# Feed-forwards: the high and low parts of x side by side, one product of 512 columns with the high weights

### What does this kernel compute?

```python
def swiglu(x, w_gate, w_up, w_down):
    return (jax.nn.silu(x @ w_gate) * (x @ w_up)) @ w_down

def swiglu_2(x, w_gu, w_down):
    gu = jnp.einsum('bsd,df->bsf', x, w_gu)
    g, u = gu[..., :D_FF], gu[..., D_FF:]
    return jnp.einsum('bsf,fd->bsd', jax.nn.silu(g) * u, w_down)
```

### Which lines change?

The high and low parts of x move into one buffer, so that the 256 columns of both lie side by side for each input tile. In the feed-forwards the product of the high weights with high x and the one with low x become one instruction of 512 columns, which fills a whole PSUM bank: the left half takes the products with high x, the right half the one of low x with the high weights. The low weights with high x are added to the left half as before. DVE adds the two halves of each bank (a reduction over a pair axis) into a buffer, ahead of silu for the gate tiles and ahead of the multiplication for the up tiles, and silu works in place on the summed gate. The gate tiles of a feed-forward's first step keep their three products, the low one now into the right half. Two other places that write the two parts of x only take the new layout.

```diff
 PER = {
     "step": {
         "weights_ready": 3, "staged": 2, "chunk_used": 3, "half_summed": 1, "gate_a": 1, "up_a": 1, "raw_a": 16, "raw_b": 16,
-        "raw_c": 16, "hi_ready": 3, "silu_done": 2, "dve_step": 2},
+        "raw_c": 16, "hi_ready": 3, "silu_done": 2, "gate_summed": 2, "dve_step": 4},
     "expert": {
         "front_ready": 11, "back_ready": 11, "down_ready": 11, "x_ready": 2, "staged": 11, "hidden_ready": 11,
         "sum_added": 2, "picked": 1, "y_copied": 1, "scatter_ready": 1, "down_used": 11, "gathered": 1,
...
         w_hi = sb("w_hi", [P, RING, 2048], F32R)
         w_lo = sb("w_lo", [P, RING, 2048], F32R)
         H = sb("H", [P, 2, D])
-        x_hi = sb("x_hi", [P, DT, T], F32R)
-        x_lo = sb("x_lo", [P, DT, T], F32R)
+        x_both = sb("x_both", [P, DT, 2, T], F32R)
+        x_hi, x_lo = x_both[:, :, 0, :], x_both[:, :, 1, :]
         k_hi = sb("k_hi", [P, 4, T], F32R)
         k_lo = sb("k_lo", [P, 4, T], F32R)
         stage = sb("stage", [P, 2, T])
...
                 mm(dst, w_lo[:, slot, w0:w0 + P], hi, start=False, stop=False, skip_group_check=True)
                 return mm(dst, w_hi[:, slot, w0:w0 + P], lo, start=False, stop=True, skip_group_check=True)
 
-            def first_tiles(dsts, slot, width=256, banks=1, shared=False):
-
+            def first_tiles(dsts, slot, width=256, banks=1, shared=False, lows=None):
+
+                lows = lows or dsts
                 if shared:
                     pe.wait_ge(s["x_ready"], n.due("x_ready"))
                 for k in range(DT):
...
                     if k % 2 == 0 and not (shared and k == 0):
                         pe.wait_ge(s["x_ready"], n.due("x_ready"))
                     ends = [mm(dst, w_hi[:, slot, k * width + u * P:k * width + (u + 1) * P], x_lo[:, k, :], start=False,
-                               stop=(k == DT - 1), skip_group_check=True) for u, dst in enumerate(dsts)]
+                               stop=(k == DT - 1), skip_group_check=True) for u, dst in enumerate(lows)]
                 return ends
 
             def col_tile(dst, slot, u, width=256, tokens=T):
 
                 for k in range(DT):
                     last = product(dst, slot, x_hi[:, k, 0:tokens], x_lo[:, k, 0:tokens], k * width + u * P, k == 0)
+                return last
+
+            def wide_tile(bank, slot, u):
+
+                for k in range(DT):
+                    w0 = k * 256 + u * P
+                    mm(PS[:, bank, :], w_hi[:, slot, w0:w0 + P], x_both[:, k, :, :].rearrange("p a n -> p (a n)"), start=(k == 0),
+                       stop=False, skip_group_check=True)
+                    last = mm(PS[:, bank, 0:T], w_lo[:, slot, w0:w0 + P], x_hi[:, k, :], start=False, stop=True,
+                              skip_group_check=True)
                 return last
 
             def c_chunk(c, tiles=2, width=256, fresh=False):
...
 
                 def first_step():
                     pe.wait_ge(s["weights_ready"], n.due("weights_ready"))
-                    gate_a, gate_b = first_tiles([PS[:, 4, 0:T], PS[:, 6, 0:T]], 0, banks=2)
+                    gate_a, gate_b = first_tiles([PS[:, 4, 0:T], PS[:, 6, 0:T]], 0, banks=2, lows=[PS[:, 4, T:], PS[:, 6, T:]])
                     gate_a.then_inc(s["gate_a"], n.one("gate_a"))
                     gate_b.then_inc(s["chunk_used"], n.one("chunk_used"))
                     zero_acc()
                     pe.wait_ge(s["weights_ready"], n.due("weights_ready"))
-                    col_tile(PS[:, 5, 0:T], 1, 0).then_inc(s["up_a"], n.one("up_a"))
-                    col_tile(PS[:, 7, 0:T], 1, 1).then_inc(s["chunk_used"], n.one("chunk_used"))
+                    wide_tile(5, 1, 0).then_inc(s["up_a"], n.one("up_a"))
+                    wide_tile(7, 1, 1).then_inc(s["chunk_used"], n.one("chunk_used"))
                     token_chunk(2, 0)
 
                 def step(turned=False):
                     pe.wait_ge(s["weights_ready"], n.due("weights_ready"))
-                    col_tile(PS[:, 4, 0:T], 0, 0).then_inc(s["gate_a"], n.one("gate_a"))
+                    wide_tile(4, 0, 0).then_inc(s["gate_a"], n.one("gate_a"))
                     pe.wait_ge(s["weights_ready"], n.due("weights_ready"))
-                    col_tile(PS[:, 5, 0:T], 1, 0).then_inc(s["up_a"], n.one("up_a"))
-                    col_tile(PS[:, 6, 0:T], 0, 1).then_inc(s["chunk_used"], n.one("chunk_used"))
+                    wide_tile(5, 1, 0).then_inc(s["up_a"], n.one("up_a"))
+                    wide_tile(6, 0, 1).then_inc(s["chunk_used"], n.one("chunk_used"))
                     if turned:
                         pe.wait_ge(s["s5c_ready"], n.due("s5c_ready"))
-                    col_tile(PS[:, 7, 0:T], 1, 1).then_inc(s["chunk_used"], n.one("chunk_used"))
+                    wide_tile(7, 1, 1).then_inc(s["chunk_used"], n.one("chunk_used"))
                     token_chunk(2, 0)
 
                 first_step()
...
             def ffn(parts={}):
 
                 def step(slots):
-                    act.wait_ge(s["gate_a"], n.due("gate_a"))
-                    fn(act_out[:, 0, :], PS[:, 4, 0:T], ACT.Silu).then_inc(s["silu_done"], n.one("silu_done"))
-                    wait_used(pos[0] + 1)
-                    fn(act_out[:, 1, :], PS[:, 6, 0:T], ACT.Silu).then_inc(s["silu_done"], n.one("silu_done"))
+                    for u in range(2):
+                        act.wait_ge(s["gate_summed"], n.due("gate_summed"))
+                        fn(act_out[:, u, :], act_out[:, u, :], ACT.Silu).then_inc(s["silu_done"], n.one("silu_done"))
                     for slot in range(slots):
                         convert(slot)
                     n.due("staged", 2)
...
                 tt(k_lo[:, k, 0:tokens], stage[:, k % 2, 0:tokens], k_hi[:, k, 0:tokens].bitcast(F32), SUB)\
                     .then_inc(s["staged"], n.one("staged"))
 
+            def halves(dst, bank):
+
+                return v.tensor_reduce(dst, PS[:, bank, :].rearrange("p (a n) -> p n a", a=2), AX_X, ADD)
+
             def ffn(parts={}):
 
                 def step(slots):
                     for u in range(2):
-                        dve.wait_ge(s["silu_done"], n.due("silu_done"))
+                        if u == 0:
+                            dve.wait_ge(s["gate_a"], n.due("gate_a"))
+                        else:
+                            wait_used(pos[0] + 1)
+                        halves(act_out[:, u, :], 4 + 2 * u)\
+                            .then_inc(s["gate_summed"], n.one("gate_summed"))
                         if u == 0:
                             dve.wait_ge(s["up_a"], n.due("up_a"))
                         else:
                             wait_used(pos[0] + 2)
-                        stage_k(u, lambda dst: tt(dst, act_out[:, u, :], PS[:, 5 + 2 * u, 0:T], MULT))
+                        then(halves(stage[:, u, :], 5 + 2 * u))
+                        dve.wait_ge(s["silu_done"], n.due("silu_done"))
+                        stage_k(u, lambda dst: tt(dst, act_out[:, u, :], stage[:, u, :], MULT))
                     for slot in range(slots):
                         convert(slot)
 
```

More of the change, by code:

```diff
@@ L367, in build @@
                  "gains_in prm_psum prm_ready setup_done h_ready half_summed rooted xh_ready x_ready gain_in weighed scaled_ready turned logit_ready "
-                 "gate_a up_a silu_done staged c_evicted tap_done silu_conv c_ready c_psum b_ready in_psum in_ready cv_ready "
+                 "gate_a up_a gate_summed silu_done staged c_evicted tap_done silu_conv c_ready c_psum b_ready in_psum in_ready cv_ready "
                  "local_psum local_masked damping_ready e_psum e_read turns_ready table_ready h5_ready y5_psum y5_done "
@@ L1522, in split_stream @@
                     act.wait_ge(s["turned"], n.due("turned"))
-                    fn(flat(x_hi[:, 2 * b:2 * b + 2, :]), PS[:, bank + b, :], ACT.Copy)\
+                    fn(x_hi[:, 2 * b:2 * b + 2, :], PS[:, bank + b, :].rearrange("p (k n) -> p k n", n=T), ACT.Copy)\
                         .then_inc(s["xh_ready"], n.one("xh_ready"))
@@ L2147, in split_stream @@
                     dve.wait_ge(s["xh_ready"], n.due("xh_ready"))
-                    tt(flat(x_lo[:, 2 * b:2 * b + 2, :]), PS[:, bank + b, :], flat(x_hi[:, 2 * b:2 * b + 2, :]).bitcast(F32), SUB)\
+                    tt(x_lo[:, 2 * b:2 * b + 2, :], PS[:, bank + b, :].rearrange("p (k n) -> p k n", n=T),
+                       x_hi[:, 2 * b:2 * b + 2, :].bitcast(F32), SUB)\
                         .then_inc(s["x_ready"], n.one("x_ready"))
```

### What did one profiled run look like?

One profiled execution on the slowest core, in us unless ns is written; L12 is line 12 of the kernel. 1 busy time (PEld: TensorE's weight loads), 2 busy tenths in 40 slices (PEclk: granted clock), 3 DMA queues, 4 the chain that ended last, 5 costly groups with the idle time before them and its releaser, 6 DMA issues.

```text
span 3065.1 us, 52178 instructions
## 1 busy us (share of the span) xinstructions
PE 2938.5 (96%) x20867; PEld 2629.9 (86%) x20867; DVE 2190.8 (71%) x2535; ACT 1711.2 (56%) x1984; POOL 205.5 (7%) x146
## 2 busy tenths in 40 slices
PE   8999899999999998999999999998899999999997
PEld 7999898989989998989899989997677787778776
DVE  5769977665567699766655555556588888888887
ACT  4447676344453476763444444443476677666765
POOL 0240113000001501130000000000000000000000
PEclk9999999999999999999999999999999999999999
DMA  7545352546555543525456445553099999999995
GB/s 213 187 152 146 111 152 97 175 144 205 178 172 165 178 132 102 161 97 172 150 193 200 157 151 179 177 188 115 33 365 363 326 342 350 327 325 343 349 326 195
DMA packets 488732, 619.85 MB, mean 202 GB/s; under 512 B 34689, under 2 KB 439059, under 8 KB 488595
## 3 DMA queue, kind: packets, MB, share of 16 engines
q1 hardware_dynamic: 488595, 617.91, 61.4%
HBM read 616.81 MB, written 1.05 MB: 202 GB/s over the span
## 4 chain that ended last, share of the span: by engine, by line
PE 79%; DVE 12%; ACT 4%; issue 3%; DMA 1%; SPq 1%; DVEq 0%; ACTq 0%
PE PS L1130 13%; PE PS L626 12%; PE PS L628 12%; PE PS L627 12%; PE PS L700 11%; PE PS L1155 3%; DVE w_lo L1696 3%; PE PS L1157 3%; PE PS L1156 3%; ACT w_hi L1230 1%; ACT w_hi L1628 1%; PE PS L1165 1%; PE PS L1107 1%; PE PS L639 1%; PE PS L641 1%
## 5 line engine op out<-in xcount | busy, mean ns | idle before, releaser
L1696 DVE TENSOR_TENSOR w_lo<-raw,w_hi 128x2048 fp32r<-128x2048 f32 x313 | 730.1, 2349 | 272.7 <-ACT w_hi L1230 271.5
L626 PE MATMUL PS<-x_hi,w_hi 128*128 128x256 f32 x3200 | 913.9, 286 | 3.7 <-DVE w_lo L1696 3.7
L627 PE MATMUL PS<-x_hi,w_lo 128*128 128x256 f32 x3200 | 907.6, 284 | 0.0
L628 PE MATMUL PS<-x_lo,w_hi 128*128 128x256 f32 x3200 | 907.4, 284 | 0.0
L1230 ACT ACTIVATE w_hi<-raw 128x2048 fp32r<-128x2048 f32 x313 | 598.5, 1913 | 414.3 <-PE PS L700 245.5
L626 PEld LDWEIGHTS PS<-x_hi,w_hi 128*128 128x128 f32 x3200 | 615.9, 192 | 11.7 <-issue 4.2
L627 PEld LDWEIGHTS PS<-x_hi,w_lo 128*128 128x128 f32 x3200 | 616.0, 192 | 1.9
L628 PEld LDWEIGHTS PS<-x_lo,w_hi 128*128 128x128 f32 x3200 | 615.9, 192 | 0.0
L1130 PE MATMUL PS<-w_hi,x_hi 128*128 128x512 f32 x704 | 285.1, 405 | 4.9 <-DVE stage L2344 4.2
L1130 PE MATMUL PS<-w_lo,x_hi 128*128 128x512 f32 x704 | 276.3, 392 | 0.0
L1130 PE MATMUL PS<-w_hi,x_lo 128*128 128x512 f32 x704 | 275.2, 391 | 0.0
(11 more groups left out here) (420 smaller groups left out, 4829.7 us busy)
## 6 DMA issues: line engine op xcount, KB each, us to landing
XC<-in_w_gu_moe_dram SPq DMA_DIRECT2D x176, 512.0 KB, 9.2
raw<-in_w_gu_moe_dram SPq DMA_DIRECT2D x132, 512.0 KB, 8.4
raw<-in_w_in_dram SPq DMA_DIRECT2D x64, 1024.0 KB, 5.7
raw<-in_ffn_w_gate_dram SPq DMA_DIRECT2D x44, 1024.0 KB, 5.4
raw<-in_ffn_w_up_dram SPq DMA_DIRECT2D x44, 1024.0 KB, 6.7
raw<-in_ffn_w_down_dram SPq DMA_DIRECT2D x44, 1024.0 KB, 5.1
raw<-in_w_down_moe_dram SPq DMA_DIRECT2D x32, 1024.0 KB, 10.3
G<-in_w_down_moe_dram SPq DMA_DIRECT2D x32, 1024.0 KB, 9.9
```

Of the source, the lines that this page charges most:

```text
L626: mm(dst, w_hi[:, slot, w0:w0 + P], hi, start=start, stop=False, skip_group_check=True)
L627: mm(dst, w_lo[:, slot, w0:w0 + P], hi, start=False, stop=False, skip_group_check=True)
L628: return mm(dst, w_hi[:, slot, w0:w0 + P], lo, start=False, stop=True, skip_group_check=True)
L1696: tt(w_lo[:, slot, :], raw[:, slot, :], w_hi[:, slot, :].bitcast(F32), SUB)\
```

### What were the times without the change?

| what | value |
|---|---|
| time, median of 3 runs | 3060.51 us (3060.46 to 3062.27) |
| span of the profiled execution | 3065.1 us |
| granted TensorE clock, mean | 0.987 |
| TensorE products busy | 2938.5 us (96%) |
| DVE busy | 2190.8 us (71%) |
| ScalarE busy | 1711.2 us (56%) |
| GpSimd busy | 205.5 us (7%) |
| chain that ended last | TensorE 79%, DVE 12%, ScalarE 4% |

### What was predicted before the run?

TensorE was taken to set the pace in the feed-forward steps. 20.7 us gained less 9.5 us lost in crowded steps gave about 11 us off, so 3,049 us, 8 times in 10 between 3,039 and 3,060.

### Did it help?

Change in run time: +0.55%.

The changed kernel takes 3079.52 us (median of 4 runs, 3075.35 to 3082.70). It is slower by 0.55%: the ratio to the kernel before is 1.0055, with a 95% interval from 1.0038 to 1.0073, which is about 17 us. The forecast was 3,049 us, between 3,039 and 3,060.

What follows compares the result with a forecast made beforehand.

Steps and rivals of the forecast that it cites:

- the reductions are mostly hidden: Plain feed-forward steps: four added DVE reductions, 0.7 us each, mostly fit before the second half of the down products.
- a few crowded early steps: Two feed-forwards with DVE state-space work: in two to three steps each, two reductions, about 1.5 us, go onto the path.
- 9.5 us: Loss in the crowded steps of two feed-forwards: 7.5 us of reductions on the path and 2 us of gain lost.
- 20.7 us gained: TensorE in five feed-forwards: 0.39 us a step off the path over 52.5 steps.
- DVE's weight splits at 3.2 us: Part of two feed-forwards: splits take 3.2 us each against 2.25 us, the ground for the slower case.
- the rival case: Some 15 steps keep 2.8 us of reductions on the path, 42 us against 20.7 gained; near 3,082 us; slower 0.10.
- 0.348 us a pair: Feed-forward steps: one product of 512 columns and one of 256, replacing three of 256 at 0.360 us.
- 0.39 us gained a step: Each feed-forward step: 32 pairs of input and hidden tile, each 0.0123 us shorter on TensorE.
- 7.5 us of reductions on the path: Two feed-forwards with state-space work: about 1.5 us in each of two to three crowded steps.
- 2 us of lost gain: The same crowded steps of two feed-forwards: TensorE's gain of 0.39 us a step is lost in them, 2 us.

Runs made afterwards that it cites:

- TensorE's part alone: Against the changed kernel, reductions taken out: silu and products read only the left halves, right halves left out of the sum; 3056.17 us, ratio 0.9976 to the kernel before.

### Why was the prediction wrong?

**The main cause.** The change moved the up tile's operand of DVE's products from PSUM to SBUF, and in the four steps of each layer's first feed-forward in which GpSimd computes, DVE products with two SBUF operands are slowed: from 0.42 us each to 1.0 and 1.4 us on average. With four reductions of 0.68 us a step on top, DVE there has almost no slack left (1.9 us in 49.5, where it had 16.7 in 54.4), the hidden units come late, and TensorE waits for them, 6.1 us in one layer and 6.2 in the other, where it had not waited before. These four steps went from 68.0 to 76.6 us in one layer and to 76.8 in the other, 17.4 us together, which is the size of the whole loss of about 17 us. Writing the up sum to PSUM instead of SBUF, and changing nothing else, brought them to 68.9 and 70.95 us, and the whole to a ratio of 1.0014 instead of 1.0055. With GpSimd's tensor products replaced by writes of zeros, they took 67.2 us, although the reductions and the SBUF operands stayed. So the loss there needs both GpSimd's products and the SBUF operand; without either it is mostly gone.

The Trainium skill says this in "SBUF — State Buffer", "Who interferes with whom": a DVE instruction with two SBUF inputs contends with a GpSimd instruction that reads SBUF, and not with one that only writes it. The traces agree on both halves: 1.0 to 1.4 us on average beside GpSimd's products, 0.42 us in the ten such operations that ran beside its writes of zeros. By the same section DVE's reductions never contend; here they kept 0.68 us beside GpSimd.

**The step that failed.** The prediction said that the reductions are mostly hidden, except in a few crowded early steps, and put 9.5 us against 20.7 us gained. They were hidden in a plain step, which takes 16.79 us with the reductions and without them. The step that failed is that the sum counted the steps beside GpSimd among those that only gain, and priced moving the up operand from PSUM to SBUF at nothing, without a reason; these steps cost 17.4 us. The prediction saw DVE's weight splits at 3.2 us instead of 2.25 us in some steps, and used that only for the rival case, in which the reductions of 2.8 us a step stay on the path; it gave "slower" a chance of 0.10. It did not ask what slowed the splits, which run on operands of their own, and so not which other operations share that condition. The row of the products said `act_out,PS` before, and the diff replaces this PSUM operand by `stage`. The rival's time, 3,082 us, came close to the measured one, but by luck: it put reductions on the path in some 15 steps, and with the reductions left and only the PSUM operand given back, the loss was about 4 us.

**The gain was half as large.** The prediction took 0.228 us for a product of 512 columns and 0.120 us for one of 256 from rows of equal products, 0.348 us a pair and 0.39 us gained a step. In turn, they take 0.353 us a pair ((16.79 less 5.50) / 32), and a plain step gained 0.19 us. (The prediction's own difference was also rounded upwards: from 11.51 us for 96 products and 5.47 for 24 it is 0.0119 us a pair and 20.0 us in all, not 0.0123 and 20.7.) The starts of the products, from TensorE's timeline of the kernel after:

```profile
129.87 0.28 PE L663 MATMUL PS<-x_both,w_lo 128*128 128x256 f32 x1
129.99 0.40 PE L661 MATMUL PS<-x_both,w_hi 128*128 128x512 f32 x1
130.22 0.28 PE L663 MATMUL PS<-x_both,w_lo 128*128 128x256 f32 x1
130.34 0.40 PE L661 MATMUL PS<-x_both,w_hi 128*128 128x512 f32 x1
```

With the eight wide products of a tile first and the eight narrow ones after them, a plain step took 16.62 us, so 0.36 us were gained. The price of each width was right, and the sum of the two in turn was not. So 0.19 us a step makes a gain of 10 us over 52.5 steps, not 20.7; TensorE's part alone, without any sum of halves, measured 0.24% faster than before, 5 to 10 us.

**The crowded steps were sized right.** The prediction put 7.5 us of reductions on the path there, beside 2 us of lost gain. The three early steps became 4.0 us longer in one layer and 2.4 us in the other, 6.4 us together, net of the gain. It is the reductions: the loss stays when the up sum goes to PSUM and when GpSimd only writes, and goes when the reductions are taken out (54.5 us against 54.7 before). TensorE waited for staged tiles there 3.0 and 1.3 us in each layer, against 1.5 us once before; so two steps in each paid about 1.4 us, as forecast. What the prediction had not counted is the clock. After the 3.0 us of the first layer it fell, to a mean of 0.66 in the stretch shown below, and the 24 down products took 7.38 us; after the same wait in the second layer it stayed at 1.00, and they took 5.76 us. These 1.6 us are the difference between the layers. The row shows the span of the stretch, its length, busy us and count of TensorE, its weight loads, DVE, ScalarE and GpSimd, granted clock, DMA share, GB/s.

```profile
68.60:72.00 3.40, 3.38 (x10) 2.75 (x11) 2.89 (x6) 2.80 (x3) 0.00 (x0) 0.66 0.00 0
```

**The sum.** The four steps beside GpSimd cost 17.4 us, the crowded steps 6.4 us, and the other steps gave 0.2 us each, in about 38 of them some 7 us. That leaves 16.5 us, near the 17 us that the ratio says. The two profiled executions differ by 8.4 us only, because the one of after was some 8 us shorter outside these steps, 3.2 us of it before the first down products (48.83 us instead of 52.02); how much of that is the change and how much differs from run to run isn't settled.

**A part of the loss is TensorE's clock.** In the four steps beside GpSimd, after the first long wait for a staged tile (2.0 us), the granted clock fell, and 12 down products took 4.45 us, where 24 take 5.5 at a granted clock of 1.00. That is 1.7 us of the first layer's loss. The second layer has one such stretch too, at 0.64, with 4.59 us for 12. TensorE was busy for 70.28 us in the first layer's four steps, and for 67.18 us with GpSimd only writing; the rest of this difference, about 1.4 us, lies in stretches at 1.00, where 12 down products after a wait took 3.06 us instead of 2.75. Windows of the kernel after, with the same columns:

```profile
141.00:146.90 5.90, 3.13 (x13) 2.17 (x12) 5.74 (x7) 4.02 (x3) 5.67 (x6) 1.00 0.00 0
146.90:151.80 4.90, 4.89 (x15) 3.87 (x16) 4.90 (x2) 0.40 (x1) 4.82 (x3) 0.65 0.06 8
151.80:160.00 8.20, 8.20 (x49) 7.22 (x48) 7.75 (x6) 1.93 (x2) 7.96 (x5) 1.00 1.03 337
186.50:190.00 3.50, 3.42 (x15) 2.84 (x16) 3.50 (x3) 0.32 (x1) 0.00 (x0) 1.00 0.00 1
```

The second one lay at 0.65 of full speed, between the two levels of 1.2 and 2.4 GHz, because the fall came within it: the first down products start 0.23 us apart, as at a granted clock of 1.00, the later ones 0.43 us apart. TensorE had been busy 3.13 of 5.90 us before. The last one follows an equal wait of 2.0 us, with TensorE busy 3.56 of 5.50 us before it, and there the clock did not fall. Over the whole kernel the mean clock is the same before and after (0.987 and 0.988).

**What stays open.** Why the second layer's steps beside GpSimd are 2 us longer than the first's with the up sum in PSUM isn't settled: TensorE waited there five times for low parts or split weights, 1.5 us in all, against once and 0.4 us in the first layer, while DVE's low parts take up to 1.5 us in both. Nor is it known why the low parts, whose operands did not change, take 1.2 us beside GpSimd in both kernels with reductions and took 0.55 us before. And it wasn't tried why a change of width costs TensorE about 5 ns a pair.

### What carries over to other kernels?

Before an operand of a DVE operation is moved, look where its operands lie and who else is at work in that stretch: an operation that reads PSUM for one operand may be safe beside GpSimd, and the same one with both in SBUF may take two to three times as long, as here. A row that is slower in one stretch than elsewhere (here the weight splits, 3.2 against 2.25 us) is a question to answer before predicting, because the change may add operations of the same kind. Read slack in the stretch with the least of it, and take the price of a sequence of matrix products from a sequence of that kind, not from rows of equal ones.

### What did the runs show of the hardware?

- DVE operations with two SBUF operands of 128x256 took 0.42 us alone. Beside GpSimd's tensor products three kinds of them took 1.0, 1.3 and 1.4 us on average in the first layer of the kernel after (single ones 0.43 to 1.52), and the one kind in the kernel before 0.55 us (0.42 to 0.91). Those of 128x2048 took 2.25 to 2.29 us alone and 3.2 us beside them. One SBUF and one PSUM operand: 0.42 us in both cases. Reductions of PSUM: 0.68 to 0.70 us in both.
- Beside GpSimd's writes of zeros, ten operations of 128x256 with two SBUF operands took 0.42 us; none of 128x2048 ran beside them.
- The same wait of 3.0 us was followed by a fall of TensorE's granted clock in one layer and by none in the other; 24 down products took 7.38 us and 5.76 us.
- Products of 512 and of 256 columns in turn took 0.353 us a pair, in two groups of eight 0.348 us (a quarter of 16.62 less 5.47 us, by eight).
